# Slices 0 and 1 of two feed-forward down stages: parts stored in DRAM, and adding DMAs in place of read-add-write windows

## The chip, the cores and the metric

The kernel runs on all 8 cores of one Trainium2 chip; every core works on its own 1024 of the 8192 positions, and the cores exchange nothing. The time is that of the slowest core, in microseconds of the device.

## The reference, cut to what matters

One layer with a residual stream h (8192 positions x 2048 channels, float32). What the change touches are the two SwiGLU feed-forward blocks, each with 5632 inner channels, at the start of the layer and near its end:

```
h = x
h = h + 0.5 * (silu(rmsnorm(h, g1) @ w_gate1) * (rmsnorm(h, g1) @ w_up1)) @ w_down1
... mixer (spatial gating and convolution), output projection ...
h = h + 0.5 * (silu(rmsnorm(h, g2) @ w_gate2) * (rmsnorm(h, g2) @ w_up2)) @ w_down2
h = h + sigmoid(rmsnorm(h, g3) @ w_ple_gate) * (p @ w_ple_proj)
out = rmsnorm(h, g4)
```

## The kernel before, in words

Everything is channel-major: a tile is 128 channels by 512 positions, and a core's positions are two halves, A and B. In the first block ("f1") a further 32 positions ahead of the core's own (the halo, H) are computed too; of A and B the first 16 columns ride along with H in one 64-column product (`down_h`, `glu_h`), so that the large matmuls there have 496 columns; in the second block ("f2") they have 512.

A feed-forward block is worked in three slices of its inner channels (16, 16 and 12 chunks of 128; `SLICES`). Each slice is a gate and up stage (`strassen`: pairs j of gate and up weights, 7 Strassen products of 8 matmuls for each of the two) and then a down stage. Slices 0 and 1 have Strassen down stages, too (`down_strassen`): 8 units q, each 7 products of 8 matmuls into four PSUM banks, in the order 2, 5, 1, 4, 3, 7, 6; two units in turn use banks 0 to 3 and 4 to 7. A unit gives two chunks (l = 0, 1) of both halves, four tiles of the residual. Units are counted through as n = 8 i + q. Slice 2's down stage is plain, and adds to a residual that is then wholly in SBUF (`resident` loads it).

In the down stages of slices 0 and 1 the residual doesn't fit in SBUF: it lies in DRAM (`hsp`; for the first slice of f1 the input xT is read). SyncE's program (`windows`, L2038) streams it through two SBUF windows of four tiles each: `win_in` loads a tile (256 KB, L2028), VectorE adds to it, `win_out` stores it (L2035), and only when that store has landed (L2050) is the tile for unit n + 2 loaded into the same place. VectorE's waits for a load are `arrived`; in f1 it waits for all four tiles at the start of a unit, since `halo_down` (L1464) writes their first columns.

VectorE's part of a unit is ten large operations: four Strassen sums on two scratch tiles P and Q (L1499, L1507, L1512, L1519; each 128 x 512 or 128 x 496, float32), and six `residual` operations (L1486, half of a source added to a window's tile). Between them it makes the five weight sums of the unit after (`w_sum`; L1313, L1315, L1317, L1322, L1327, each 128 x 1024 bf16). ScalarE's part is one copy of a bank to P (L1024). TensorE's product 2 waits for the weight sum L1322 of its unit, product 3 for L1499, product 6 for L1512.

Weights come as 1 MB tiles of bf16 (read as 2 MB of float32, converted in flight) on GpSimd's DMA queue (L2008), in a fixed order, into a ring with five places in these blocks; a place is free again when its tile's last reader on TensorE is done, for a pair's tile that is product 5, the fourth of seven. So the tiles of pair j + 2 (up) and j + 3 (gate) are asked for in pair j. GpSimd also waits in this order for everything that its program puts between the loads.

The heart of VectorE's unit, as a sample:

```
e.tensor_tensor(Q[:, lo:], ps[:, b, lo:], P[:, lo:], ALU.subtract)
arrived(A, 1)
residual(A, 1, ps[:, b, lo:])
```

Of the kernel before, what the change touches and what calls it, by code (L numbers as in the profile page):

```python
# [11 lines left out]
D = 2048  # L12
FF = 5632
T = 1024
TN = 512
# [199 lines left out]
def build_nc():  # L215
# [22 lines left out]
    hspv = hsp.rearrange("p (x k n) -> p x k n", x=2, n=TN)  # L238
    oTv = oT.rearrange("(k p) n -> p k n", p=128)
# [148 lines left out]
    hw_in = [sem("hw_in%d" % i) for i in range(8)]  # L388
    hw_out = [sem("hw_out%d" % i) for i in range(8)]
# [541 lines left out]
    def act_prog(e):  # L931
# [81 lines left out]
        def down_copy(s, i, q):  # L1013
            lo = HE if s == "f1" else 0
            n, u = 8 * i + q, q % 2
            use = (s, "DP", n)
            was = tmps.holder[u]
            tmps.holder[u] = use
            tmps.holder[2 + u] = (s, "DQ", n)
            if was is not None:  # L1020
                freed = marks.freed.get(("tmp", was), (g_ok, 1))
                e.wait_ge(freed[0], freed[1])
            e.wait_ge(mm_ok, at(mm_ok, (s, "D", 2, n)))
            e.activation(tP[u][:, lo:], ps[:, 4 * u, lo:], AF.Copy).then_inc(s4_ok, ev(s4_ok, (s, "D", n)))  # L1024

        def ffn(s, nxt):
            halo = s == "f1"
            for i in range(3):
# [189 lines left out]
    def dve_prog(e):  # L1218
# [250 lines left out]

        def down_strassen(s, i, q):  # L1470
# [14 lines left out]
            def residual(x, l, src):  # L1485
                return e.scalar_tensor_tensor(w[:, x, l, lo:], src, 0.5, w[:, x, l, lo:], ALU.mult, ALU.add)  # L1486

            def arrived(x, l):
                v = hw_in[4 * u + 2 * x + l]
                e.wait_ge(v, 16 * at(v, (s, n, x, l)))  # L1490

            if s == "f1":
                for x in (A, B):
                    for l in range(2):
                        arrived(x, l)
# [3 lines left out]
            e.tensor_tensor(P[:, lo:], P[:, lo:], ps[:, b + 1, lo:], ALU.add).then_inc(  # L1499
                st_ok, ev(st_ok, (s, "D", n, "r")))  # L1500
            following(7)
            if q == 7:
# [4 lines left out]
            e.tensor_tensor(Q[:, lo:], ps[:, b, lo:], P[:, lo:], ALU.subtract).then_inc(  # L1507
                st_ok, ev(st_ok, (s, "D", n, "q")))
            arrived(A, 1)
            residual(A, 1, ps[:, b, lo:]).then_inc(h_ok, ev(h_ok, (s, i, A, 2 * q + 1), [("bank", (s, "D", 2, n))]))  # L1510
            e.wait_ge(st_ok, at(st_ok, (s, "D", n, "q")))
            e.tensor_tensor(Q[:, lo:], Q[:, lo:], ps[:, b + 2, lo:], ALU.add).then_inc(  # L1512
                st_ok, ev(st_ok, (s, "D", n, "q1")))
            following(6)
            if q == 7:
                next_pair(6, 0)
                next_pair(6, 1)
            e.wait_ge(mm_ok, at(mm_ok, (s, "D", 3, n)))
            e.tensor_tensor(P[:, lo:], ps[:, b + 1, lo:], P[:, lo:], ALU.subtract).then_inc(  # L1519
                st_ok, ev(st_ok, (s, "D", n, "p")))  # L1520
            arrived(B, 0)
            residual(B, 0, ps[:, b + 1, lo:]).then_inc(h_ok, ev(h_ok, (s, i, B, 2 * q), [("bank", (s, "D", 5, n))]))
            arrived(A, 0)
            e.wait_ge(st_ok, at(st_ok, (s, "D", n, "q1")))
            residual(A, 0, Q[:, lo:]).then_inc(st_ok, ev(st_ok, (s, "D", n, "h11")))
# [6 lines left out]
            e.wait_ge(st_ok, at(st_ok, (s, "D", n, "h11")))  # L1532
            residual(A, 0, ps[:, b + 3, lo:]).then_inc(h_ok, ev(h_ok, (s, i, A, 2 * q), [("bank", (s, "D", 7, n))]))
            arrived(B, 1)
            e.wait_ge(st_ok, at(st_ok, (s, "D", n, "p")))
            residual(B, 1, P[:, lo:]).then_inc(
                st_ok, ev(st_ok, (s, "D", n, "h22"), [("tmp", (s, "DP", n)), ("tmp", (s, "DQ", n))]))
# [4 lines left out]
            e.wait_ge(st_ok, at(st_ok, (s, "D", n, "h22")))  # L1542
            residual(B, 1, ps[:, b + 2, lo:]).then_inc(
                h_ok, ev(h_ok, (s, i, B, 2 * q + 1), [("bank", (s, "D", 1, n))]))
# [3 lines left out]
        def ffn(s, vi, nxt, vn):  # L1548
            halo = s == "f1"
            lo = HE if halo else 0  # L1550
            for i in range(3):
# [43 lines left out]
                for x, q in down_units(i, halo):  # L1595
# [10 lines left out]
                    for l in range(2):  # L1606
# [6 lines left out]
                        if i == 2 and x == B and dc >= 6:  # L1613
                            if dc == 6:
                                for v in hw_out[4:8]:
# [293 lines left out]
    def pool_prog(e):  # L1909
        e.dma_start(out=wmT[:, :, :], in_=wsT_d.rearrange("p (g i) -> p g i", i=128)).then_inc(wm_ld, 16)  # L1910
        p_start = before.index(order.index(("f2e", 0)))
        def sums(s, x, lo, hi):
# [44 lines left out]
        for t, (name, j) in enumerate(order):  # L1957
# [50 lines left out]
            e.dma_start(out=ring[:, place[t], 0:nk_of(t) * 256], in_=wd[name][j]).then_inc(w_ld[place[t]], 16)  # L2008
        sums("fin", B, 2, 4)
# [4 lines left out]
    def sp_prog(e):  # L2014
# [10 lines left out]
        def win_in(s, n, x, l):  # L2025
            q, v = n % 8, hw_in[4 * (n % 2) + 2 * x + l]
            of = xTv[:, 2 * q + l, x * TN:x * TN + TN] if s == "f1" and n < 8 else hspv[:, x, 2 * q + l, :]
            e.dma_start(out=win(s, n % 2)[:, x, l, :], in_=of).then_inc(v, 16 * ev(v, (s, n, x, l)))  # L2028

        def win_out(s, n, x, l):  # L2030
            i, q, v = n // 8, n % 8, hw_out[4 * (n % 2) + 2 * x + l]
            e.wait_ge(h_ok, at(h_ok, (s, i, x, 2 * q + l)))
            if s == "f1":
                e.wait_ge(hh_ok, at(hh_ok, (s, i, q)))
            e.dma_start(out=hspv[:, x, 2 * q + l, :], in_=win(s, n % 2)[:, x, l, :]).then_inc(  # L2035
                v, 16 * ev(v, (s, n)))

        def windows(s):  # L2038

            e.wait_ge(xn_ok, at(xn_ok, (s, B, NDC - 1)))  # L2040
            for n in range(2):
                for x, l in ((A, 1), (B, 0), (A, 0), (B, 1)):
                    win_in(s, n, x, l)
            for n in range(16):
                for two in (((A, 1), (B, 0)), ((A, 0), (B, 1))):
                    for x, l in two:
                        win_out(s, n, x, l)
                    for x, l in two:
                        v = hw_out[4 * (n % 2) + 2 * x + l]
                        e.wait_ge(v, 16 * at(v, (s, n)))  # L2050
                        if n + 2 < 16:
                            win_in(s, n + 2, x, l)
# [16 lines left out]
        windows("f1")  # L2069
# [29 lines left out]
        windows("f2")  # L2099
# [106 lines left out]
```

## Time and profile before

| what | value |
|---|---|
| median of 3 runs | 3049.1 us (3043.02, 3049.1, 3290.07) |
| profiled execution | 3040.63 us, its span 3039.1 us |
| spans of the 8 cores | 3029.9 to 3039.1 us |
| TensorE busy | 2909.8 us (96% of the span) |
| VectorE busy | 1912.6 us (63%) |
| ScalarE, GpSimd busy | 479.6 us (16%), 359.8 us (12%) |
| DMA, GpSimd's queue | 54.1% of 16 engines' span |
| DMA, SyncE's queue | 13.0% of 16 engines' span |

Matmuls are pipelined, so TensorE's busy share overstates its use; what counts is where it sits idle and for whom. The profile's page and all views quoted are of core 1, the slowest. The run of 3290.07 us is disturbed and left out of comparisons. In a timeline, a line in brackets at the end gives the idle time before the instruction and who ended it.

### The profile page before, as it was taken

How to read it: one execution, taken by the hardware profiler on the slowest of the kernel's cores; microseconds unless marked ns; L12 is line 12 of the kernel's file. 1: busy time of each engine (PE TensorE's matmuls, PEld its weight loads, DVE VectorE, ACT ScalarE, POOL GpSimd, SP SyncE). 2: the span in 40 equal slices, each digit the busy share in tenths (PEclk: the TensorE clock that was granted, in tenths of full speed). 3: DMA queues.
4: the chain of work that ended last, by engine and by line, in shares of the span. 5: the costliest groups of instructions: out<-in, count | busy, mean ns of one | idle time of the engine just before them, and what ended most of it. 6: DMA issues, size and time to landing. Idle time of an engine off the chain costs nothing.

```text
span 3039.1 us, 49467 instructions; the slowest of 8 cores (3029.9 to 3039.1 us)
## 1 busy us (share of the span) xinstructions
PE 2909.8 (96%) x17753; PEld 1375.9 (45%) x17753; DVE 1912.6 (63%) x2983; ACT 479.6 (16%) x813; POOL 359.8 (12%) x453
## 2 busy tenths in 40 slices
PE   5999899989999999999999999999997999899997
PEld 2554355444544444444444444444443444344445
DVE  2477566866646887841788842256775777566467
ACT  2111011101112121030012030121100110011233
POOL 0000000000023031110022110220000000000431
PEclk9999999999999999999999999999999999999999
DMA  8545754476477768889859999855467646764643
GB/s 195 106 86 118 189 138 84 95 191 159 84 202 162 130 123 142 148 149 153 146 112 162 148 163 200 187 125 119 93 138 189 128 84 135 183 140 98 149 79 112
DMA packets 97517, 421.39 MB, mean 139 GB/s; under 512 B 12416, under 2 KB 16768, under 8 KB 58240
## 3 DMA queue, kind: packets, MB, share of 16 engines
q0 software_dynamic: 40880, 291.26, 54.1%
q1 hardware_dynamic: 56400, 126.97, 13.0%
q8 instruction: 148, 2.42, 0.3%
q14 instruction: 89, 0.73, 0.1%
HBM read 650.72 MB, written 58.72 MB: 233 GB/s over the span
## 4 chain that ended last, share of the span: by engine, by line
PE 76%; DMA 14%; DVE 5%; issue 3%; SPq 1%; ACT 0%; DVEq 0%; POOL 0%; POOLq 0%; ACTq 0%
PE ps L528 33%; PE ps L598 29%; PE ps L788 7%; DMA hsp<-h 6%; DMA hsp<-low 5%; PE ps L719 4%; DMA low<-xT 1%; PE ps L757 1%; DMA ring<-f1g 1%; DVE h L1226 1%; DMA h<-hsp 1%; DVE low L1226 1%; SPq L2028 1%; SPq L2035 0%; PE ps L653 0%
## 5 line engine op out<-in xcount | busy, mean ns | idle before, releaser
L528 PE MATMUL ps<-low,ring 128*128 128x512 bf16 (+1 forms) x4032 | 764.8, 348 | 2.8 <-DVE low L1715 2.8
L528 PEld LDWEIGHTS ps<-low,ring 128*128 128x128 bf16 x4032 | 347.5, 98 | 396.4 <-issue 16.2
L598 PE MATMUL ps<-low,ring 128*128 128x512 bf16 x1920 | 419.1, 379 | 2.1 <-DVE ring L1322 1.3
L598 PE MATMUL ps<-h,ring 128*128 128x496 bf16 x1824 | 388.4, 372 | 0.1
L1690 DVE SCALAR_TENSOR_TENSOR h<-low,dww_sb,h 128x512 f32<-128x512 bf16 x480 | 362.9, 820 | 0.0
L598 PEld LDWEIGHTS ps<-low,ring 128*128 128x128 bf16 x1920 | 187.5, 98 | 230.0 <-issue 4.9
L598 PEld LDWEIGHTS ps<-h,ring 128*128 128x128 bf16 x1824 | 177.0, 98 | 199.4 <-issue 1.3
L528 PE MATMUL ps<-h,ring 128*128 128x496 bf16 (+2 forms) x1024 | 203.5, 354 | 16.0 <-DVE h L1226 9.7
L653 PE MATMUL ps<-low,ring 128*128 128x496 bf16 x640 | 148.1, 385 | 30.0 <-DVE tmp L1499 28.0
L653 PE MATMUL ps<-h,ring 128*128 128x512 bf16 x640 | 147.1, 390 | 27.8 <-DVE ring L1322 26.9
L528 PEld LDWEIGHTS ps<-h,ring 128*128 128x128 bf16 x1024 | 100.7, 99 | 111.3 <-issue 24.2
L1920 POOL TENSOR_TENSOR rs<-rs,sq 128x512 f32<-128x512 f32 x105 | 126.0, 1200 | 200.2 <-ACT sq L949 197.0
L1765 DVE TENSOR_TENSOR tmp<-tmp,ps 128x512 f32<-128x512 f32 x32 | 22.0, 687 | 160.4 <-PE ps L788 160.4
L2008 POOL DMA_DIRECT2D ring<-win x96 | 51.8, 541 | 543.4 <-PE ps L528 382.7
L1381 DVE TENSOR_TENSOR tmp<-tmp,ps 128x512 f32<-128x512 f32 (+1 forms) x78 | 52.8, 678 | 97.5 <-PE ps L598 97.5
L528 PE MATMUL ps<-ring,low 128*128 128x512 bf16 x512 | 113.6, 379 | 0.0
L653 PEld LDWEIGHTS ps<-h,ring 128*128 128x128 bf16 x640 | 63.0, 100 | 111.5 <-issue 43.1
L788 PE MATMUL ps<-h,ring 128*128 128x512 bf16 x512 | 113.1, 379 | 0.0
L788 PE MATMUL ps<-low,ring 128*128 128x512 bf16 x512 | 112.8, 379 | 0.0
L653 PEld LDWEIGHTS ps<-low,ring 128*128 128x128 bf16 x640 | 61.3, 100 | 107.6 <-issue 48.5
L1124 ACT ACTIVATE tmp<-ps 128x512 f32<-128x512 f32 x64 | 37.8, 598 | 325.9 <-PE ps L528 325.8
L719 PE MATMUL ps<-h,ring 128*128 128x512 bf16 x384 | 83.2, 379 | 0.0
(194 smaller groups left out, 3163.2 us busy)
## 6 DMA issues: line engine op xcount, KB each, us to landing
ring<-win POOLq DMA_DIRECT2D x96, 1024.0 KB, 10.4
ring<-f1g POOLq DMA_DIRECT2D x22, 1024.0 KB, 11.5
ring<-f1u POOLq DMA_DIRECT2D x22, 1024.0 KB, 9.7
ring<-f2g POOLq DMA_DIRECT2D x22, 1024.0 KB, 12.1
ring<-f2u POOLq DMA_DIRECT2D x22, 1024.0 KB, 9.7
ring<-f1d POOLq DMA_DIRECT2D x16, 1024.0 KB, 10.4
hsp<-h SPq DMA_DIRECT2D x64, 256.0 KB, 7.2
hsp<-low SPq DMA_DIRECT2D x64, 256.0 KB, 6.4
```

The costliest lines, as they stand in the source:

```text
L528: ins = e.matmul(out, lhs(k), rhs(k), start=(first and k == 0), stop=(k == nk - 1), skip_group_check=True)
L598: ins = e.matmul(ps[:, b, lo:], w[:, k, :], xo[:, k, lo:], start=(k == 0 and m in (4, 3, 1, 6)), stop=(k == 7), skip_group_check=True)
L653: ins = e.matmul(ps[:, b, lo:], w[:, k, :], go[:, k, lo:], start=(k == 0 and m in (2, 5, 1, 7)), stop=(k == 7), skip_group_check=True)
L719: ins = e.matmul(ps[:, b, lo:], wt[:, k, l * 128:(l + 1) * 128], gbuf[:, k, x, lo:], start=(k == 0), stop=(k == nk - 1), skip_group_check= ...
L757: ins = e.matmul(ps[j * CR:(j + 1) * CR, CONV_BANKS[i], :], dg[p][rows, d, k, :], z_view(p, c)[rows, 2 + k:2 + k + TN], start=(k == 0), st ...
L788: ins = e.matmul(ps[:, b, :], wt[:, k, l * 128:(l + 1) * 128], src[:, k, :], start=(k == 0), stop=(k == NDC - 1), skip_group_check=True)
L1124: e.activation(tmp[:, i, :], ps[:, banks.where[use], :], AF.Sigmoid).then_inc(gate_ok, ev(gate_ok, use, [("bank", use)]))
L1226: e.scalar_tensor_tensor(xr(s, x, dc), hs[s][:, x, dc, :], vecs[:, vi, dc:dc + 1], rs[:, x, :], ALU.mult, ALU.mult).then_inc(xn_ok, ev(xn_ ...
L1381: e.tensor_tensor(tP[g][:, lo:], tP[g][:, lo:], ps[:, 2 + g, lo:], ALU.add).then_inc(st_ok, ev(st_ok, (s, j, "r", g)))
L1690: ins = e.scalar_tensor_tensor(R1[:, c, :], z[:, 2 + k:2 + k + TN], dww[:, c, k:k + 1], R1[:, c, :], ALU.mult, ALU.add)
L1920: e.tensor_tensor(rs[:, x, :], rs[:, x, :], sq[:, sqs.where.get((s, x, dc), 0), :], ALU.add).then_inc(sum_ok, ev(sum_ok, (s, x, dc), [("sq ...
L2008: e.dma_start(out=ring[:, place[t], 0:nk_of(t) * 256], in_=wd[name][j]).then_inc(w_ld[place[t]], 16)
```

## The change

The down stages of slices 0 and 1 no longer read the residual. ScalarE writes two of a unit's four tiles (`part`: half of banks 4u and 4u + 1) and VectorE the two others (`half_of`) into the same two SBUF windows; in f1 ScalarE also writes the first 16 columns (`edges`). VectorE's large operations of a unit fall from ten to six. SyncE (`store_parts`) stores each half of a window as one DMA of 512 KB into a new DRAM tensor `dsp`, one for each slice. GpSimd (`add_to_h`) issues, behind the weight loads of four pairs of the next gate and up stage, eight DRAM to DRAM DMAs of 1 MB that add `dsp` into `hsp`. For the first slice of f1 `hsp` must hold x first: SyncE copies it there with eight 1 MB DRAM to DRAM DMAs once xn is complete. The diff, cut to its core:

```
 def down_copy(s, i, q):                                    # ScalarE
-            e.activation(tP[u][:, lo:], ps[:, 4 * u, lo:], AF.Copy)
+            e.activation(tP[u][:, lo:], ps[:, 4 * u, lo:], AF.Copy, scale=0.5)
+        def window_free(s, n, x):
+            if n > 1:
+                v = stored[2 * (n % 2) + x]
+                e.wait_ge(v, 16 * at(v, (s, n - 2)))
+        def part(s, i, q, x, l):
+            n, b = 8 * i + q, 4 * (q % 2) + (0 if x == A else 1)
+            e.wait_ge(st_ok, at(st_ok, (s, "D", n, "q" if x == A else "p")))
+            window_free(s, n, x)
+            e.activation(win(s, q % 2)[:, x, l, lo:], ps[:, b, lo:], AF.Copy, scale=0.5)
+        def edges(s, i, q):
+            e.wait_ge(mm_ok, at(mm_ok, (s, "dh", i, q)))
+            for x in (A, B):
+                window_free(s, n, x)
+                e.activation(win(s, q % 2)[:, x, :, 0:HE], down[:, :, e0:e0 + HE], AF.Copy, scale=0.5)
...
+                    if halo:
+                        edges(s, i, 0)
                     for q in range(8):
                         down_copy(s, i, q)
+                        part(s, i, q, A, 1)
+                        part(s, i, q, B, 0)
+                        if halo and q < 7:
+                            edges(s, i, q + 1)
 def down_strassen(s, i, q):                                # VectorE
-            if s == "f1":
-                (arrived of all four tiles)
-                halo_down(s, i, q, w, 0)
+            if s == "f1":
+                halo_sum(s, i, q)
             e.wait_ge(mm_ok, at(mm_ok, (s, "D", 5, n)))
             e.wait_ge(s4_ok, at(s4_ok, (s, "D", n)))
-            e.tensor_tensor(P[:, lo:], P[:, lo:], ps[:, b + 1, lo:], ALU.add)
+            half_of(P, b + 1, ALU.add, P)
             following(7)
-            e.tensor_tensor(Q[:, lo:], ps[:, b, lo:], P[:, lo:], ALU.subtract)
-            arrived(A, 1)
-            residual(A, 1, ps[:, b, lo:])
-            e.tensor_tensor(Q[:, lo:], Q[:, lo:], ps[:, b + 2, lo:], ALU.add)
+            half_of(Q, b, ALU.subtract, P)
             following(6)
+            half_of(Q, b + 2, ALU.add, Q)
-            e.tensor_tensor(P[:, lo:], ps[:, b + 1, lo:], P[:, lo:], ALU.subtract)
-            arrived(B, 0)
-            residual(B, 0, ps[:, b + 1, lo:])
-            arrived(A, 0)
-            residual(A, 0, Q[:, lo:])
+            half_of(P, b + 1, ALU.subtract, P)
             following(2)
             following(5)
-            residual(A, 0, ps[:, b + 3, lo:])
-            arrived(B, 1)
-            residual(B, 1, P[:, lo:])
+            window_free(A)
+            half_of(w[:, A, 0, :], b + 3, ALU.add, Q)
             following(1)
-            residual(B, 1, ps[:, b + 2, lo:])
+            window_free(B)
+            half_of(w[:, B, 1, :], b + 2, ALU.add, P)
 def pool_prog(e):                                          # GpSimd
+        def adds_of(s):
+            for i in range(2):
+                for k, (j, g) in enumerate((j, g) for j in pairs(s, i + 1)[2:6] for g in "gu"):
+                    yield (s + g, j), (i, k % 2, k // 2)
+        def add_to_h(s, i, x, q):
+            if q == 0:
+                for u in range(2):
+                    e.wait_ge(stored[2 * u + x], 16 * at(stored[2 * u + x], (s, 8 * i + 6 + u)))
...
+            e.dma_start(out=hspv[:, x, 4 * q:4 * q + 4, :], in_=dspv[i, :, x, 4 * q:4 * q + 4, :],
+                        accum_op=ALU.add, max_dma_last_dim=512)
...
             e.dma_start(out=ring[:, place[t], 0:nk_of(t) * 256], in_=wd[name][j])
+            if (name, j) in adds:
+                add_to_h(*adds[name, j])
 def sp_prog(e):                                            # SyncE
-        (win_in, win_out, windows)
+        def store_parts(s):
+            for n in range(16):
+                i, q = n // 8, n % 8
+                for x in (A, B):
+                    e.wait_ge(part_ok, at(part_ok, (s, n, x)))
+                    e.wait_ge(h_ok, at(h_ok, (s, i, x, 2 * q + x)))
+                    e.dma_start(out=dspv[i, :, x, 2 * q:2 * q + 2, :], in_=win(s, n % 2)[:, x, :, :])
+            (waits for the last four stores)
+            for x in (A, B):
+                e.wait_ge(summed_in[x], 16 * at(summed_in[x], (s, 1, 3)))
-        windows("f1")
+        e.wait_ge(xn_ok, at(xn_ok, ("f1", B, NDC - 1)))
+        for q in range(4):
+            for x in (A, B):
+                e.dma_start(out=hspv[:, x, 4 * q:4 * q + 4, :],
+                            in_=xTv[:, 4 * q:4 * q + 4, x * TN:x * TN + TN])
+        store_parts("f1")
...
-        windows("f2")
+        store_parts("f2")
```

## Rows read from the trace of the kernel before

**Rows 1.** The page: busy time by engine, and the chain that ended last by line.

```profile
PE 2909.8 (96%) x17753; PEld 1375.9 (45%) x17753; DVE 1912.6 (63%) x2983; ACT 479.6 (16%) x813; POOL 359.8 (12%) x453
PE ps L528 33%; PE ps L598 29%; PE ps L788 7%; DMA hsp<-h 6%; DMA hsp<-low 5%; PE ps L719 4%; DMA low<-xT 1%; PE ps L757 1%; DMA ring<-f1g 1%; DVE h L1226 1%; DMA h<-hsp 1%; DVE low L1226 1%; SPq L2028 1%; SPq L2035 0%; PE ps L653 0%
```

**Rows 2.** Timeline of TensorE, f2's two down stages: start, length, instruction, idle before.

```profile
2229.71 7.07 PE L653 MATMUL ps<-h,ring 128*128 128x512 bf16 x32
...
2242.43 8.79 PE L653 MATMUL ps<-h,ring 128*128 128x512 bf16 x40
...
2254.70 8.79 PE L653 MATMUL ps<-h,ring 128*128 128x512 bf16 x40
...
2301.57 10.69 PE L653 MATMUL ps<-h,ring 128*128 128x512 bf16 x40 [8.81 <-DVE ring L1322]
...
2346.41 7.07 PE L598 MATMUL ps<-low,ring 128*128 128x512 bf16 x32
...
2540.88 7.07 PE L653 MATMUL ps<-h,ring 128*128 128x512 bf16 x32
...
2658.80 7.07 PE L598 MATMUL ps<-low,ring 128*128 128x512 bf16 x32
```

**Rows 3.** Timeline of TensorE, f1's two down stages.

```profile
267.76 3.51 PE L653 MATMUL ps<-low,ring 128*128 128x496 bf16 x16
...
280.66 3.51 PE L653 MATMUL ps<-low,ring 128*128 128x496 bf16 x16
...
293.55 3.51 PE L653 MATMUL ps<-low,ring 128*128 128x496 bf16 x16
...
391.31 7.07 PE L598 MATMUL ps<-h,ring 128*128 128x496 bf16 x32
...
592.94 3.51 PE L653 MATMUL ps<-low,ring 128*128 128x496 bf16 x16
...
714.03 7.07 PE L598 MATMUL ps<-h,ring 128*128 128x496 bf16 x32
```

**Rows 4.** Timeline of VectorE in the same stages.

```profile
352.43 0.29 DVE L1464 SCALAR_TENSOR_TENSOR low<-ps,low 128x32 f32<-128x32 f32 x2 [7.14 <-DMA low<-xT]
...
2300.13 0.69 DVE L1486 SCALAR_TENSOR_TENSOR low<-tmp,low 128x512 f32<-128x512 f32 x1 [8.70 <-DMA low<-hsp]
```

**Rows 5.** SyncE's window stores (line L2035) and ScalarE's copy.

```profile
DMA to landing us min/median/max: 2.0/6.9/15.3
361.92 0.59 ACT L1024 ACTIVATE tmp<-ps 128x496 f32<-128x496 f32 x1 [16.43 <-PE ps L653]
```

**Rows 6.** The page: DMA queues, bytes in DRAM.

```profile
q0 software_dynamic: 40880, 291.26, 54.1%
q1 hardware_dynamic: 56400, 126.97, 13.0%
HBM read 650.72 MB, written 58.72 MB: 233 GB/s over the span
```

**Rows 7.** Windows: length, busy time by engine, clock, DMA share, GB/s.

```profile
3.00:20.00 17.00, 6.02 (x12) 1.26 (x12) 0.48 (x1) 7.85 (x13) 0.00 (x0) 1.00 1.00 269
391.30:593.00 201.70, 201.65 (x1378) 101.65 (x1377) 140.34 (x233) 29.91 (x54) 8.46 (x16) 1.00 0.50 103
```

**Rows 8.** Timelines of GpSimd and TensorE in f1's second gate and up stage.

```profile
405.81 0.53 POOL L2008 DMA_DIRECT2D ring<-f1u  x1 [16.61 <-PE ps L598]
...
423.51 2.03 PE L528 MATMUL ps<-xnh,ring 128*128 128x64 bf16 x64
```

**Rows 9.** Timelines of SyncE, GpSimd and TensorE near f1's first Strassen pair.

```profile
95.13 1.75 SPq L2028 DMA_DIRECT2D h<-xT  x4
...
108.03 0.53 POOL L2008 DMA_DIRECT2D ring<-f1g  x1 [41.97 <-PE ps L528]
...
138.53 0.53 POOL L2008 DMA_DIRECT2D ring<-f1u  x1 [14.20 <-PE ps L528]
...
148.93 2.03 PE L528 MATMUL ps<-xnh,ring 128*128 128x64 bf16 x64 [2.38 <-DMA ring<-f1u]
```

More of the change, by code:

```diff
@@ L387, in build_nc @@
     gs_ok = sem("gs_ok")
-    hw_in = [sem("hw_in%d" % i) for i in range(8)]
-    hw_out = [sem("hw_out%d" % i) for i in range(8)]
+    summed_in = [sem("summed_in%d" % x) for x in range(2)]
+    x_hsp = [sem("x_hsp%d" % x) for x in range(2)]
+    part_ok = sem("part_ok")
+    stored = [sem("stored%d" % i) for i in range(4)]
     hh_ok = sem("hh_ok")
@@ L1468, in halo_down, with halo_sum @@
                 hh_ok, ev(hh_ok, (s, i, q), [("bank", use)]))
+        def halo_sum(s, i, q):
+            use = (s, "dh", i, q)
+            e.wait_ge(part_ok, at(part_ok, (s, 8 * i + q, H)))
+            down = ps[:, banks.where.get(use, 0), 0:2 * HW].rearrange("p (k n) -> p k n", n=HW)
+            e.scalar_tensor_tensor(hh[:, 2 * q:2 * q + 2, :], down[:, :, 0:HN], 0.5, hh[:, 2 * q:2 * q + 2, :],
+                                   ALU.mult, ALU.add).then_inc(hh_ok, ev(hh_ok, (s, i, q), [("bank", use)]))
         def down_strassen(s, i, q):
@@ L1483, in next_pair, with half_of, window_free @@
                 w_sum(("p", s, pairs(s, i + 1)[0], g), m)
[L1485 to L1490, printed above, removed]
+            def half_of(out, bank, op, other):
+                return e.scalar_tensor_tensor(out[:, lo:], ps[:, bank, lo:], 0.5, other[:, lo:], ALU.mult, op)
+            def window_free(x):
+                if n > 1:
+                    v = stored[2 * u + x]
+                    e.wait_ge(v, 16 * at(v, (s, n - 2)))
             if s == "f1":
-                for x in (A, B):
-                    for l in range(2):
-                        arrived(x, l)
-                halo_down(s, i, q, w, 0)
+                halo_sum(s, i, q)
             e.wait_ge(mm_ok, at(mm_ok, (s, "D", 5, n)))
             e.wait_ge(s4_ok, at(s4_ok, (s, "D", n)))
-            e.tensor_tensor(P[:, lo:], P[:, lo:], ps[:, b + 1, lo:], ALU.add).then_inc(
-                st_ok, ev(st_ok, (s, "D", n, "r")))
+            half_of(P, b + 1, ALU.add, P).then_inc(st_ok, ev(st_ok, (s, "D", n, "r")))
             following(7)
@@ L1506, in down_strassen @@
             e.wait_ge(st_ok, at(st_ok, (s, "D", n, "r")))
-            e.tensor_tensor(Q[:, lo:], ps[:, b, lo:], P[:, lo:], ALU.subtract).then_inc(
-                st_ok, ev(st_ok, (s, "D", n, "q")))
-            arrived(A, 1)
[L1510 to L1513, printed above, removed]
+            half_of(Q, b, ALU.subtract, P).then_inc(st_ok, ev(st_ok, (s, "D", n, "q")))
             following(6)
@@ L1614, in ffn @@
                             if dc == 6:
-                                for v in hw_out[4:8]:
+                                for v in stored[2:4]:
                                     e.wait_ge(v, 16 * at(v, (s, 15)))
@@ L2023, in sp_prog @@
         e.dma_start(out=dww[:, :, :], in_=dww_d.rearrange("p (c k) -> p c k", k=CW)).then_inc(cst, 16)
[L2025 to L2032, printed above, removed]
-            if s == "f1":
[L2034 to L2043, printed above, removed]
-            for n in range(16):
[L2045 to L2052, printed above, removed]
+        def store_parts(s):
+            for n in range(16):
+                i, q = n // 8, n % 8
+                for x in (A, B):
+                    v = stored[2 * (n % 2) + x]
+                    e.wait_ge(part_ok, at(part_ok, (s, n, x)))
+                    e.wait_ge(h_ok, at(h_ok, (s, i, x, 2 * q + x)))
+                    e.dma_start(out=dspv[i, :, x, 2 * q:2 * q + 2, :], in_=win(s, n % 2)[:, x, :, :]).then_inc(
+                        v, 16 * ev(v, (s, n)))
+            for n in (14, 15):
+                for v in stored[2 * (n % 2):2 * (n % 2) + 2]:
+                    e.wait_ge(v, 16 * at(v, (s, n)))
+            for x in (A, B):
+                e.wait_ge(summed_in[x], 16 * at(summed_in[x], (s, 1, 3)))
         def resident(s, to, js):
```

46 lines of the change are left out of this document (32 added, 14 removed).

## The prediction

> **What bounds the kernel now.** I read the busy line of the page first: TensorE is busy for 96% of the span, so only stretches in which it waits can be won. The chain of waits in the same group names them: 6% and 5% of the chain run through the stores `hsp<-h` and `hsp<-low`, which belong to the windows of the Strassen down stages [rows 1]. The timeline of TensorE then shows how. In f2 a unit that nothing disturbs takes 2254.70 - 2242.43 = 12.27 us, but later in the stage TensorE sits idle for 8.81 us ahead of one unit, put down to a weight sum of VectorE [rows 2]. VectorE's timeline says who was really late: it had sat for 8.70 us until the DMA of a residual tile had landed, and the weight sum was queued behind that wait; in f1 it sits for 7.14 us at the start of a unit, likewise for a DMA [rows 4]. So these stages run at the pace of the round trip store, landing, load, landing of a window, and this begins after the first few units, whose windows were loaded ahead.
>
> **The change, part by part.**
>
> **Waits for residual tiles go.** What a stage takes without them is worked out from undisturbed units. f2: the first unit takes 2242.43 - 2229.71 = 12.72, the others 12.27, in all 12.72 + 7 x 12.27 = 98.6. The two stages take 2346.41 - 2229.71 = 116.7 and 2658.80 - 2540.88 = 117.9 [rows 2]; they can lose 18.1 and 19.3. f1: a unit takes 293.55 - 280.66 = 12.89 with its 32 halo matmuls, and the last has 64 instead, 0.93 more: 8 x 12.89 + 0.93 = 104.05. The stages take 391.31 - 267.76 = 123.55 and 714.03 - 592.94 = 121.09 [rows 3]; they can lose 19.5 and 17.0. Sum: **-73.9 us**. The small stalls of the pairs just behind the stages I leave where they are.
>
> **VectorE's four operations fewer** (each about 0.69 [rows 4]) gain nothing more, because an undisturbed unit already holds TensorE's pace with ten. They only add slack: with these and five weight sums of the same length it has 11 operations for 12.27 us.
>
> **ScalarE's copies** are two more of 0.59 us a unit and in f1 two small ones; it idles 16.43 us between copies [rows 5], and that idle time hides them. They do put waits ahead of the next `down_copy`: `edges` of unit n + 1 writes the window of unit n - 1 and waits for both its stores. The second of these is asked for about 1.5 us into unit n; `down_copy` of n + 1 is due 12.89 + 1.7 = 14.6 us into it, and TensorE's products 4 and 3 wait for that copy. A landing below about 12.5 us is therefore free; those of before take 6.9 in the median and 15.3 at most [rows 5]. A 512 KB store is twice as long in data but there is half the window traffic. I take 1 us for the whole kernel; the ends are 0 and 14 late units of f1 by 15.3 - 12.5 = 2.8, that is 39 us.
>
> **Copying x to hsp** (8 x 1 MB, asked for from about 95 on) meets weight loads that come just in time: before, TensorE already waited 2.38 us for the tile asked for at 138.53, and four loads are asked for from 108.03 to 138.53 [rows 9]. A weight load occupies the engines for 0.50 x 201.7 / 16 = 6.3 us (16 loads in that window [rows 7]). With the engines busy all along, the fourth lands at 95.3 + C + 4 x 6.3 + 2 = 122.5 + C for copies of C in all, against 148.8 before, so that C above 26 costs. The x loads, with the same 2 KB rows, ran at 269 GB/s with the engines at full share [rows 7]: C = 8.4 MB / 269 = 31. Take **+5 us**. The ends: 0, if the copies go as SyncE's queue in the mean (126.97 MB in 13.0% of 3039 us, 321 GB/s [rows 6], C = 26), and +14, if bytes read and written both count: 709 MB in the queues' 67% of the span are 348 GB/s [rows 6], C = 48, of which only about half gets ahead of the loads.
>
> **The adding DMAs** stand in the weights' own queue, behind the loads of four pairs, each two loads and two adds. No row shows one. Its occupancy X has as lower end a plain 1 MB transfer, 1.05 MB / 321 = 3.3 us, and as upper end all its memory bytes, 3.15 MB / 348 = 9.1 us [rows 6]. I take two reads for each write at the queue's rate, **6.5 us**, because the queue rate comes from packets of the same 2 KB. Is that late for anybody? Counted from the start of the stage, the first add can run from about 8.5 (last store asked for at 1.5, landing 6.9 later [rows 5]; GpSimd waits there, but its next load is due only at 405.81 - 391.31 = 14.5 [rows 3, 8]). From there the queue never runs dry, and the tile most pressed, the "up" tile of the sixth pair, has seven adds and six loads ahead of it: it lands at 8.5 + 7 X + 7 x 6.3 + 2 = 54.6 + 7 X. TensorE's halo product needs the third pair's tile at 423.51 - 391.31 = 32.2 [rows 3, 8], and the sixth's three pairs of 25.3 later, at 108.1. So X may be 7.6 in f1; in f2, where a pair takes (2540.88 - 2346.41) / 8 = 24.3 [rows 2] and VectorE is the first reader, about 7.3. At 6.5 the adds cost nothing, and only by 5 us of slack; each us of X beyond costs 7 us in each of four stages. Descriptors and issue on GpSimd (about 0.5 us for a load [rows 9]) lie in its idle time. SyncE's wait for all adds ahead of the resident loads ends near 110 us of a stage of 150, and the loads behind it wait for the last pair anyway: 0.
>
> On X the Trainium skill speaks on both sides, and I weigh it against these bounds. Collectives: The Full Stack, section "The bandwidth ceiling: the fold count and why AG ≠ RS ≠ AR", has the add itself free, and the second source read as the price, nearly a halved rate (1.93); by it X is 2 x 3.3, and the sum below stands. HBM Reference, section "Specifications (TRN2)", lets two cores share about 716 GB/s; estimated by it, an add that moves 3.15 MB takes 8.8 us, and the sum would be that of the first rival. No row here decides between them.
>
> **Sum**: 3040.6 - 73.9 + 5 + 1 = 2972.7 against the profiled execution. The undisturbed runs shown lie at 3043.0 and 3049.1, that is 2 to 8 above it, so that a median of **2977 us** is forecast, 2.4% below 3049.1.
>
> **The rivals.**
>
> **Memory bytes count** (about 3037). Reads and writes together fill the memory, X = 9.1, C = 48. The adds are then late by 7 x (9.1 - 7.5) = 11 a stage, 45 in all, and the copies cost 14: 3040.6 - 73.9 + 45 + 14 + 1 = 3027, as a median about 3031; with the stores slowed a little, up to 3040. For it: all 8 cores add at the same time, and the x loads reached just 269 GB/s. Against it: the share of 0.50 in a gate and up stage [rows 7] leaves half of the engines' time free, and the prefetch of two and a half pairs swallows the first four adds whatever they cost up to 9. Chance 0.27.
>
> **The adds block the weights' queue** (about 3170, slower). A packet of an add reads its destination, and writes it only then; if the engine doesn't overlap such packets well, X is twice 7 or more. Place: the up tiles of the fourth to sixth pair, read by `glu_h` and the weight sums. With X = 14 it is 7 x (14 - 7.5) = 45 us a stage, 182 in all: 3040.6 - 73.9 + 182 + 14 + 1 = 3164, with the 2 to 8 about 3170. The kernel is slower by over 2% once X passes about 12. For it: nothing in the trace shows an add, and it is behind one on the same queue that each weight load stands. Against it: the queue works through 291.26 / 1.05 = 278 loads of 147 packets each in 54.1% of the span, 5.9 us a load, with no gap between packets to be seen [rows 6]. The Trainium skill (DMA: Bandwidth & Descriptors, section "Two DMAs through the same engine are not ordered") tells of a second read-modify-write that read stale data right behind the first, which would mean overlapping packets, and speaks against this rival. Chance 0.13.
>
> **The stores take the loads' place** (about 3010). `edges` or `window_free` waits for landings over 12.5 us, and the down stages keep half of their stalls: -37 instead of -74. Chance 0.08. A further 0.04 for the down stages gaining little, because something else than the residual's arrival holds them; the undisturbed first units speak against it.
>
> **How the numbers follow.** The forecast has 0.48. Its own range is 2963 (nothing of the copies shows) to 2993 (some of them and a little of the adds). For 8 in 10 it must reach over the memory rival and the stores: **2960 to 3042**. Two per cent, about what a measurement of this kernel can tell from no change, is 61 us, or below 2988. Faster by more: nearly all of the forecast's 0.48 and a little of the stores' case, 0.49. Slower by more, over 3110: most of the blocking rival and a worse form of the memory one, 0.13. Within 2%: 0.38.
>
> **What would show it.** In the changed profile: units of 12.3 and 12.9 us through all four down stages, with no idle time on TensorE put down to weight sums or to product 3's sum, shows the first step; a stage of 98.6 or 104 us. The landing of adds less than about 9 us behind their turn, and the DMA share in the four middle pairs near 0.50 + 13 / 25.3 = 1.0 but with TensorE at full, shows X. TensorE idle for DMA of `f1u` or `f2u` tiles in the fifth and sixth pair would show X above 7.5, and at 139 to 155 us a wait of 7 instead of 2.4 the copies. ScalarE waiting for DMA ahead of `edges` would show the stores. I am wrong if an add takes over 8 us, or if the stages keep their length.

## The result, and the profile after

The changed kernel takes **3062.3 us** (median of all six runs) where the kernel before takes 3047.9 in the same comparison. In some executions of either kernel one die or both run some per cent longer at a lower granted clock; the ratios and all times from here on leave such executions out, and in the last experiment the views are of a core of the other die. The medians are then 3061.3 and 3044.8 us, the ratio is 1.0053, and its 95% interval 1.0036 to 1.0071. The change makes the kernel 0.5% slower, and the time lies outside the range of 2960 to 3042. The profiled execution took 3060.63 us with a span of 3059.1 on its slowest core, 20.0 us more than the span of before.

The lengths of the four down stages, from the starts of their first matmul and of the next stage's first in the timelines of TensorE; those of before are worked out from [rows 2, 3]:

```
stage of              before    changed
f1, slice 0           123.55     102.11
f1, slice 1           121.09     102.11
f2, slice 0           116.70      97.21
f2, slice 1           117.92      97.21
```

In the groups by line of the changed kernel (line, engine, operation, tiles, count, busy us, mean ns, idle us before them and its releaser) the down stages' matmuls have next to no idle time left; before, these two groups waited 58 us. The lines of before stand first (L653), those of the changed kernel behind them (L657):

```profile
L653 PE MATMUL ps<-low,ring 128*128 128x496 bf16 x640 | 148.1, 385 | 30.0 <-DVE tmp L1499 28.0 <-issue 1.1
L653 PE MATMUL ps<-h,ring 128*128 128x512 bf16 x640 | 147.1, 390 | 27.8 <-DVE ring L1322 26.9 <-DVE tmp L1499 0.7
...
L657 PE MATMUL ps<-h,ring 128*128 128x512 bf16 x640 | 141.1, 379 | 0.7 <-DVE tmp L1531 0.7
L657 PE MATMUL ps<-low,ring 128*128 128x496 bf16 x640 | 139.1, 372 | 0.0
```

The stages lost more than this idle time, since matmuls ran slower behind the waits: the window of f1's first down stage had a granted clock of 0.94 before and has 1.00 now (length, busy time by engine, clock, DMA share, GB/s; before first):

```profile
267.76:391.31 123.55, 109.07 (x737) 52.79 (x736) 77.46 (x150) 5.58 (x10) 4.22 (x8) 0.94 0.73 176
...
280.85:382.96 102.11, 102.11 (x738) 52.23 (x737) 61.08 (x107) 16.22 (x42) 4.23 (x8) 1.00 0.68 151
```

So the waits that the change aimed at are gone, and the four stages are 80.6 us shorter. Waits came back elsewhere. The waits of TensorE in the changed kernel (us in all, times, longest):

```profile
PE ps L532 <- DMA ring<-f1u: 48.2, 8, 7.5
PE ps L602 <- DVE h L1434: 32.4, 6, 7.8
```

The first is the halo product waiting for an "up" weight tile. The second looks like VectorE, but VectorE itself waited; this is its weight sum L1352 (the sum for product 6 of the next pair), the first reader of a tile:

```profile
  DMA ring<-f2u: 66.0, 7
  DMA ring<-f1u: 34.4, 8
```

Both are the DMA of up tiles. Where it happens is seen in f1's stage behind the first down stage, first in windows, then in the timeline of TensorE:

```profile
400.00:425.00 25.00, 25.00 (x176) 12.56 (x174) 16.48 (x27) 3.85 (x7) 4.23 (x4) 1.00 1.19 134
425.00:450.00 25.00, 17.49 (x113) 9.06 (x111) 11.57 (x19) 2.40 (x4) 3.82 (x4) 0.89 1.13 125
475.00:500.00 25.00, 18.60 (x136) 10.54 (x137) 11.61 (x19) 2.06 (x4) 3.60 (x4) 0.86 1.14 127
525.00:550.00 25.00, 25.00 (x176) 12.72 (x175) 16.22 (x28) 3.85 (x7) 1.06 (x2) 1.00 0.53 99
```

```profile
448.01 3.46 PE L532 MATMUL ps<-xnh,ring 128*128 128x64 bf16 x64 [7.51 <-DMA ring<-f1u]
...
481.40 3.57 PE L532 MATMUL ps<-xnh,ring 128*128 128x64 bf16 x64 [6.51 <-DMA ring<-f1u]
...
513.86 3.57 PE L532 MATMUL ps<-xnh,ring 128*128 128x64 bf16 x64 [5.22 <-DMA ring<-f1u]
```

While the adds run, the DMA engines' share is 1.13 to 1.19 (it adds up the time that the packets took, and packets that overlap count twice, so that it can pass 1), and TensorE stalls once a pair, at the halo product; when they end, the share is back at 0.53 and the stalls are gone. In the windows with a stall the granted clock is 0.86 to 0.89, a mean of its two levels, 2.4 GHz (1.00) and 1.2, and after a stall the 64 halo matmuls take 3.5 us instead of the 2.03 of [rows 8]. GpSimd's timeline gives the pace, 16.4 to 16.7 us for one load and one add:

```profile
440.10 2.08 POOL L1962 DMA_DIRECT2D hsp<-dsp  x1 [13.95 <-issue]
441.29 1.48 POOL L2061 DMA_DIRECT2D ring<-f1g  x1
456.81 2.10 POOL L1962 DMA_DIRECT2D hsp<-dsp  x1 [14.04 <-PE ps L602]
458.00 1.51 POOL L2061 DMA_DIRECT2D ring<-f1u  x1
473.23 2.08 POOL L1962 DMA_DIRECT2D hsp<-dsp  x1 [13.73 <-PE ps L602]
```

And at the start, where the copies of x meet loads that come just in time, the single wait of 2.38 us [rows 9] has become two:

```profile
142.60 3.57 PE L532 MATMUL ps<-xnh,ring 128*128 128x64 bf16 x64 [5.35 <-DMA ring<-f1u]
...
159.81 3.57 PE L532 MATMUL ps<-xnh,ring 128*128 128x64 bf16 x64 [6.26 <-DMA ring<-f1u]
```

The whole account, from the starts of the stages on the slowest core of each (core 1 before, core 5 now):

```
                                            before    changed    difference
start to f1's first Strassen pair           139.69     145.99       +6.3
f1's first five pairs                       128.07     134.86       +6.8
four down stages                            479.26     398.64      -80.6
f1, 8 pairs behind slice 0                  201.63     227.06      +25.4
f2, 8 pairs behind slice 0                  194.47     215.29      +20.8
f1's slice 2, mixer, to f2's slice 0       1515.68    1537.37      +21.7
f2's slice 2 to the end                     380.3      399.9       +19.6
sum                                                                +20.0
```

### The profile page after: what moved, and what is told of

Same layout as the page of the kernel before. It is cut to its first block, busy times and chain, and to the rows that moved or that the text cites. A ratio compares the mean times of both kernels' runs of the same rounds, so it can differ in the third digit from the quotient of the medians.

```text
span 3059.1 us, 49060 instructions; the slowest of 8 cores (3025.9 to 3059.1 us)
## 1 busy us (share of the span) xinstructions
PE 2916.6 (95%) x17753; PEld 1390.2 (45%) x17753; DVE 1835.7 (60%) x2823; ACT 519.7 (17%) x909; POOL 430.0 (14%) x485
## 3 DMA queue, kind: packets, MB, share of 16 engines
q0 software_dynamic: 106928, 324.82, 67.1%
HBM read 659.10 MB, written 100.66 MB: 248 GB/s over the span
## 4 chain that ended last, share of the span: by engine, by line
PE 76%; issue 11%; DMA 7%; DVE 4%; POOL 2%; ACT 0%; SPq 0%; DVEq 0%; POOLq 0%; ACTq 0%
PE ps L532 33%; PE ps L602 18%; PE ps L657 12%; PE ps L792 7%; PE ps L723 4%; DMA ring<-f1u 3%; DMA ring<-f2u 1%; POOL hsp L1962 1%; PE ps L761 1%; DMA low<-xT 1%; DMA ring<-f1g 1%; DMA dsp<-h 1%; DVE h L1263 1%; DVE low L1263 1%; POOL ring L2061 0%
## 5 line engine op out<-in xcount | busy, mean ns | idle before, releaser
L532 PEld LDWEIGHTS ps<-low,ring 128*128 128x128 bf16 x4032 | 347.2, 98 | 396.5 <-issue 16.1
L602 PE MATMUL ps<-low,ring 128*128 128x512 bf16 x1920 | 418.1, 379 | 0.0
L602 PEld LDWEIGHTS ps<-low,ring 128*128 128x128 bf16 x1920 | 187.8, 98 | 226.7 <-issue 0.4
L602 PEld LDWEIGHTS ps<-h,ring 128*128 128x128 bf16 x1824 | 178.5, 99 | 202.2 <-issue 6.1
L1531 DVE SCALAR_TENSOR_TENSOR tmp<-ps,tmp 128x496 f32<-128x496 f32 (+1 forms) x128 | 84.1, 678 | 146.4 <-PE ps L657 146.4
L532 PEld LDWEIGHTS ps<-h,ring 128*128 128x128 bf16 x1024 | 100.5, 99 | 110.4 <-issue 23.9
L657 PE MATMUL ps<-h,ring 128*128 128x512 bf16 x640 | 141.1, 379 | 0.7 <-DVE tmp L1531 0.7
L657 PE MATMUL ps<-low,ring 128*128 128x496 bf16 x640 | 139.1, 372 | 0.0
L1352 DVE TENSOR_TENSOR Cc<-ring 128x1024 bf16<-128x1024 bf16 x110 | 73.3, 684 | 100.4 <-DMA ring<-f2u 66.0
L1962 POOL DMA_DIRECT2D hsp<-dsp x32 | 67.1, 2097 | 421.4 <-PE ps L602 265.1
L532 PE MATMUL ps<-xnh,ring 128*128 128x64 bf16 (+1 forms) x1920 | 72.0, 201 | 48.2 <-DMA ring<-f1u 48.2
L792 PE MATMUL ps<-h,ring 128*128 128x512 bf16 x512 | 113.1, 379 | 0.0
L602 PE MATMUL ps<-low,Cc 128*128 128x512 bf16 x320 | 82.1, 415 | 32.4 <-DVE h L1434 32.4
## 6 DMA issues: line engine op xcount, KB each, us to landing
ring<-f2u POOLq DMA_DIRECT2D x22, 1024.0 KB, 11.6
```

What stands on the lines that cost most here:

```text
L532: ins = e.matmul(out, lhs(k), rhs(k), start=(first and k == 0), stop=(k == nk - 1), skip_group_check=True)
L602: ins = e.matmul(ps[:, b, lo:], w[:, k, :], xo[:, k, lo:], start=(k == 0 and m in (4, 3, 1, 6)), stop=(k == 7), skip_group_check=True)
L657: ins = e.matmul(ps[:, b, lo:], w[:, k, :], go[:, k, lo:], start=(k == 0 and m in (2, 5, 1, 7)), stop=(k == 7), skip_group_check=True)
L792: ins = e.matmul(ps[:, b, :], wt[:, k, l * 128:(l + 1) * 128], src[:, k, :], start=(k == 0), stop=(k == NDC - 1), skip_group_check=True)
L1352: ins = e.tensor_tensor(out, w21, w11, ALU.subtract)
L1531: return e.scalar_tensor_tensor(out[:, lo:], ps[:, bank, lo:], 0.5, other[:, lo:], ALU.mult, op)
```

## Experiments

Theory 1: the adding DMAs occupy the DMA engines far longer than forecast, and make the weight tiles behind them late. Rivals: something else in the change; GpSimd, which sits for some 14 us between its issues; the number of packets; a slow-down of loads wherever an add stands beside them.

**Without the adds.** The parts of slices 0 and 1 are then missing from the residual.

```
-                add_to_h(*adds[name, j])
+                pass
```

> The changed kernel without its 32 adding DMAs and without SyncE's waits for them, so that the parts of slices 0 and 1 are never added to the residual. Theory 1 (the adds occupy the DMA engines about 10 us each and make the weight tiles late): the four gate and up stages behind a Strassen down stage return to the length of before (201.6 us and 194.5 us for the two that have 8 pairs), all DMA waits but those near 140 us go, and the time is 3062 - 87 = about 2975 us. Rival (the slower stages come from something else in the change, such as ScalarE's copies or the x copy): at least half of the loss stays, over 3020 us.

Measured: 2974.1 us (the runs are 2972.8, 2974.1 and 2994.0), a ratio of 0.9778 (0.9684 to 0.9872). All four stages went back: 201.4, 193.4, 1514.1 and 380.2 us. The 87.5 us of loss belong to the adds; against this run itself the changed kernel's four stages are 90.5 us longer. The first five pairs take 136.2 us here too, so that loss is another's. The stage of 8 pairs, in f1:

```profile
385.70:587.10 201.40, 201.40 (x1377) 101.67 (x1376) 137.52 (x228) 29.94 (x54) 8.46 (x16) 1.00 0.53 91
```

Its 16 loads occupy the engines for 0.53 x 201.4 = 106.7 us, 6.7 each. This is the base line for what follows.

**Plain copies in the adds' places.** The parts overwrite the residual instead of being added.

```
             e.dma_start(out=hspv[...], in_=dspv[...],
-                        accum_op=ALU.add, max_dma_last_dim=512)
+                        max_dma_last_dim=512)
```

> The changed kernel with the adding DMAs turned into plain DRAM to DRAM copies of the same tiles, rows, queue and places: the parts overwrite the residual instead of being added to it. If the second read is what an add costs, a copy occupies the engines about half as long as an add (5 us against 10), the loads are no longer late, and the time is near that without adds, 2975 to 2985 us. If the cost is the number of packets or of descriptors on GpSimd's queue, whatever they do, the time stays near 3060 us.

Measured: 2971.7 us, a single run, so that the stages carry the argument: 201.4 and 193.4 us. Nothing is late. The same window here:

```profile
384.30:585.70 201.40, 201.40 (x1378) 101.66 (x1377) 137.50 (x228) 29.90 (x54) 17.98 (x24) 1.00 0.76 133
```

Eight copies occupy (0.76 - 0.53) x 201.4 = 46 us, **5.8 us each** (6.0 by the same reading in f2's stage, 0.80 against 0.55 of 193.4 us). It isn't the bytes stored, the queue or the place that makes an add late. What is left is what an add does beyond a copy, and its packets, which are more and smaller.

**Longer rows.** An add of 1 MB in rows of 512 elements makes (106928 - 40880) / 32 = 2064 packets, by the queue's count in the changed kernel and in [rows 6]; that is about 512 bytes a packet, a quarter of its row. A copy in the same rows makes only (49584 - 40880) / 32 = 272.

```
-                        accum_op=ALU.add, max_dma_last_dim=512)
+                        accum_op=ALU.add, max_dma_last_dim=2048)
```

> The changed kernel with the adding DMAs cut into rows of 2048 elements instead of 512 (max_dma_last_dim). With 512 the trace has some 2064 packets for each add of 1 MB, 512 bytes each. If the packets' number makes the add slow, rows four times as long make the add 6.5 us or less in place of about 10, and the kernel goes to 2975 to 2990 us. If the add is bound by its reads and the memory whatever the rows, the time stays within 5 us of 3062.

Measured: 3056.7 us, a ratio of 1.0038 (1.0018 to 1.0057), no gain that the intervals tell apart. The packets did fall:

```profile
q0 software_dynamic: 57776, 324.82, 66.3%
```

(57776 - 40880) / 32 = 528 an add, a quarter. GpSimd changed, too. Ahead of its adds it sat idle for 118.0 us on "issue" in the changed kernel, and here for 15.0; it now issues a load and its add back to back:

```profile
428.96 1.07 POOL L2061 DMA_DIRECT2D ring<-f1g  x1
429.49 1.84 POOL L1962 DMA_DIRECT2D hsp<-dsp  x1
461.56 0.55 POOL L2061 DMA_DIRECT2D ring<-f1u  x1 [30.23 <-PE ps L602]
462.10 1.31 POOL L1962 DMA_DIRECT2D hsp<-dsp  x1
```

Yet the stages of 8 pairs take 225.4 and 212.6 us. So two rivals fall with one run: neither the packets' number nor GpSimd's issue sets the pace. My expectation named the first as a likely cause, and missed.

**The copies of x, later.** Two experiments. The first holds each copy behind product 5 of a pair:

```
         for q in range(4):
             for x in (A, B):
+                e.wait_ge(mm_ok, at(mm_ok, ("f1", "M", 5, 3 + q, x)))
```

> The changed kernel with the eight copies of x to hsp held back, one behind each product 5 of f1's pairs 3 to 6, instead of all at once from 95 us on. Theory: the copies made the first Strassen pairs wait for weights; the first pair starts at 139.7 instead of 146.0 us, the stage of five pairs takes 128 instead of 134.9 us, and the kernel gains 10 to 13 us, 3050 us. Rival: held back copies meet the same just-in-time loads later and gain under 3 us.

Measured: 3053.8 us, ratio 1.0028 (1.0014 to 1.0042), 7.5 us below the changed kernel and not 10 to 13. The first pair starts at 138.6, but the five pairs take 132.7 us where 128 were expected, and TensorE waits for an up tile three times in them (2.1, 2.5 and 0.5 us) where it did once before. Product 5 is where GpSimd asks for two weight tiles, the first of them at 155.1 us, 0.4 behind the first copy; that the copies collide with these is argued from the better place below. For the second experiment, with the place moved, see "Spread adds" below.

**Adds spread.** One add behind each of eight loads in 8 pairs, in place of eight in four pairs; in the stages of 6 pairs, four behind gate loads and four behind slice 2's down tiles; a semaphore for each piece.

```
+            one = [(s + "g", j) for j in range(10, 16)] + [(s + "d", 8), (s + "d", 10)]
+            two = [(s + "g", j) for j in range(18, 22)] + [(s + "e", j) for j in (0, 2, 3, 4)]
...
+                e.wait_ge(summed_in[x][q], 16 * at(summed_in[x][q], (s, 1, q)))
                 e.dma_start(out=to[:, x, 4 * q:4 * q + 4, :], in_=hspv[:, x, 4 * q:4 * q + 4, :])
```

> The changed kernel with its adds spread: one behind each of six gate loads and two down loads in the stages of 8 pairs, and in the stages of 6 pairs four behind gate loads and four behind the loads of slice 2's down tiles; each 4-chunk piece has its own semaphore, and a resident load waits for its own piece alone. An add and a load took 16.4 us together with the engines full, so an add is about 10 us. Theory (the DMA engines' time is short only where two adds stand beside two loads): a pair then has 2 x 6.3 + 10.1 = 22.7 us of DMA in 25.3 (24.3 in f2); the stages of 8 pairs return from 227.1 and 215.3 to about 202 and 195 us, the others lose at most 5 us each, and the time is 3062 - 46 - 35 = about 2980 us. Rival (an accumulating DMA slows the loads beside it by more than its share, wherever it stands): the stages of 8 pairs stay over 212 and 205 us, and the time stays over 3030 us.

Measured: 2997.0 us, ratio **0.9837** (0.9819 to 0.9855). The stages of 8 pairs are back at 202.1 and 193.4 us, with the adds in them:

```profile
384.70:586.80 202.10, 201.55 (x1377) 101.60 (x1376) 137.59 (x228) 29.89 (x54) 25.80 (x24) 1.00 0.95 133
```

0.95 x 202.1 - 106.7 = 85 us, **10.7 us an add**, with TensorE busy throughout. The same reading gives more in f2's stage, (1.02 - 0.55) x 193.4 / 8 = 11.4:

```profile
2307.90:2501.30 193.40, 193.40 (x898) 87.70 (x897) 137.51 (x220) 28.56 (x47) 25.82 (x24) 1.00 1.02 140
```

and 11.6 in both stages of the variant below (0.99 and 1.03). The pace in the full stretch of the changed kernel gives less, 16.4 - 6.7 = 9.7. An add is thus worth 9.7 us as time in the queue and 10.7 to 11.6 as packet time, which counts overlaps twice. The rival (loads suffer wherever an add stands) falls. The time missed the forecast of 2980 by 17 us. f2's last part, from slice 2 to the end, still takes 397.8 us (380.2 without adds), and f1's slice 2 to f2's slice 0 takes 1521.8 (1514.1). In the variant with spread adds and later copies the loss at the end is one wait, for a down tile of slice 2, behind six pairs in which the DMA share was 1.06:

```profile
2584.00:2729.00 145.00, 145.00 (x673) 65.73 (x672) 94.80 (x150) 21.81 (x36) 21.53 (x19) 1.00 1.06 149
...
PE ps L724 <- DMA ring<-f2e: 16.6, 1, 16.6
```

Six pairs of 24.2 us haven't the DMA time for eight adds: 12 x 6.7 + 8 x 10.7 = 166 us in 145. I had allowed 5 us for it.

**Spread adds, and the copies behind product 3**, two at a time, where the pair has not asked for its loads yet (the first copies start at 174.4 us, the loads behind them at 183.4).

```
         for q in range(4):
+            e.wait_ge(mm_ok, at(mm_ok, ("f1", "M", 3, 4 + q, 0)))
             for x in (A, B):
```

> As the spread adds, with the copies of x to hsp in four lots of two, each behind product 3 of f1's pairs 4 to 7, where no weight load is under way. If the copies at 95 us cost the first Strassen pairs 13 us and this place is free, it is 11 to 13 us faster than with the spread adds alone, about 2968 us; the rival, that the copies collide with loads wherever they stand, gives under 5 us.

Measured: 2984.6 us, ratio **0.9796** (0.9780 to 0.9811), 12.4 us below the spread adds alone, as forecast; the 2968 misses by the same 17 us as the 2980 that it was worked out from. The first pair starts at 139.5 and the five pairs take 129.8 us. The copies cost what their place makes them cost: f1's first down stage starts at 267.8 without them (the kernel before), at 280.9 with the copies at 95 us (13.1 later), at 271.3 with them behind product 5 (3.5 later) and at 269.4 behind product 3 (1.6 later).

**Adding from SBUF, without the second tensor.** GpSimd stores each half window straight into hsp with an accumulating DMA; the plain stores, `dsp` and the DRAM to DRAM adds are gone. The copies of x stand behind product 3.

```
+        def add_to_h(s, n):
+            for x in (A, B):
+                v = stored[2 * (n % 2) + x]
+                e.wait_ge(part_ok, at(part_ok, (s, n, x)))
+                e.wait_ge(h_ok, at(h_ok, (s, i, x, 2 * q + x)))
...
+                e.dma_start(out=hspv[:, x, 2 * q:2 * q + 2, :], in_=win(s, n % 2)[:, x, :, :],
+                            accum_op=ALU.add, max_dma_last_dim=1024)
...
-            if (name, j) in adds:
-                add_to_h(*adds[name, j])
+            if before[t] is not None and order[before[t]][0] in ("f1d", "f2d"):
+                add_to_h(order[before[t]][0][0:2], order[before[t]][1])
```

> GpSimd stores each half window of a down unit straight into hsp with an accumulating DMA (512 KB, source in SBUF, rows of 1024 elements), behind the load that takes the unit's own weight place; dsp, its plain stores and the DRAM to DRAM adds are gone; the copies of x wait for product 3 of pairs 4 to 7. If an add's price is its second source read, 1 MB costs about 9 to 10 us here too: 6.3 + 9.5 = 15.8 us of DMA in a unit of 12.3 to 12.9, so that a down stage of 8 units grows from 98 and 104 us to about 110 to 125, and the gate and up stages return to 201.6 and 194.5: 2972 + 4 x 15 = about 3030 us. If the DRAM source is what makes it slow, an add from SBUF costs 5 us and all stages are undisturbed, 2960 to 2970 us.

Measured: 2963.2 us (two runs, 2962.8 and 2963.6), ratio **0.9726** (0.9703 to 0.9749): faster than the kernel before by 2.7%, and than every other version. The views below are of core 0. f2's first down stage takes 97.2 us with adds in it, and f1's first 104.5; the window of f2's is shown first for this kernel, then, in the next fence, for the variant without adds:

```profile
2190.47:2287.68 97.21, 96.44 (x440) 43.66 (x448) 60.90 (x99) 14.96 (x25) 22.51 (x22) 1.00 0.99 141
```

```profile
2203.30:2300.50 97.20, 96.91 (x449) 43.67 (x448) 60.90 (x99) 14.99 (x25) 4.23 (x8) 1.00 0.75 159
```

With plain stores the stage occupies the engines for 72.9 us, with adds for 96.2. Less the 8 loads of 6.7, a MB costs 2.4 us stored and **5.3 us added**; in f1's stages the same reading gives 2.0 (0.68 of 102.1 us) and 6.8 (1.03 of 104.5). That fits the expectation's second branch, and not its first, which had 9 to 10 us and 3030 us. These adds also differ from the others in size (512 KB) and place, so the lower price is put down to the source in SBUF, and not shown to be that alone. There is just room: at 0.99 the stage has no DMA time left, and in f1 ScalarE's next copy came late three times (3.7 us in all on TensorE), because `edges` waited for the landing of an add. Two of the places in the timeline of TensorE:

```profile
351.65 3.51 PE L657 MATMUL ps<-low,ring 128*128 128x496 bf16 x16 [1.14 <-ACT tmp L1028]
...
366.28 3.51 PE L657 MATMUL ps<-low,ring 128*128 128x496 bf16 x16 [0.89 <-ACT tmp L1028]
```

and who waited for the adding stores on ScalarE, line L1054 being the copy in `edges`:

```profile
  ACT low L1054: 33.6, 11
  ACT h L1054: 29.5, 10
```

## Why the prediction was wrong

**The waits for residual tiles**: right in mechanism, and larger than said. The forecast was 73.9 us, and 80.6 came. The part that VectorE's four operations fewer "gain nothing more" was wrong by nearly all of the difference: a unit of f1 takes about 12.65 us and one of f2 12.08, not the 12.89 and 12.27 of undisturbed units before, some 0.2 us in each of 32 units. The traces show who held them. In an undisturbed unit of f2 before, VectorE works without a gap from the end of product 4 on, and the weight sum of the next unit (L1322) is the eighth operation in this row; it ends at 2254.55, and TensorE's next unit starts at 2254.70 [rows 2]. In the changed kernel the same sum (L1359) ends at 2272.44, and the next unit starts at 2274.19:

```profile
2249.67 0.69 DVE L1507 TENSOR_TENSOR tmp<-ps,tmp 128x512 f32<-128x512 f32 x1 [2.17 <-PE ps L653]
...
2253.87 0.68 DVE L1322 TENSOR_TENSOR ring<-ring 128x1024 bf16<-128x1024 bf16 x1
...
2271.76 0.68 DVE L1359 TENSOR_TENSOR ring<-ring 128x1024 bf16<-128x1024 bf16 x1
```

Three of the seven operations ahead of L1322 were `residual` ones, so the unit that the prediction took as TensorE's own pace was held by VectorE. TensorE's timeline names no idle time there, since the ends of matmuls are modelled: a group of 16 has a length of 3.62 us in both kernels, but the next unit started 3.65 us after the group's start before, and starts 3.45 after it now.

**ScalarE's copies and the stores**: right. The stores of 512 KB landed in 7.7 to 11.1 us, under the 12.5 that were free, and no down stage waited for them. GpSimd's first add did, and ran 10.7 us into f1's stage, not 8.5. The rival of the stores did not happen.

**Copying x**: right in place and kind, mis-sized. The term was +5 and measured 13. C was taken as 31 us at the rate of a load; DRAM to DRAM a plain copy costs 5.8 us a MB (measured in the adds' places), that is 46 us for eight, close to the upper end of 48, whose +14 nearly came.

**The adding DMAs: the step that failed.** The condition was right, the value was not. I put X at 6.5 us, as two passes at 3.3, "because the queue rate comes from packets of the same 2 KB". That 3.3 was the mean of SyncE's queue, whose DMAs all have SBUF on one side. The measured prices for 1 MB, as packet time of the 16 engines, are these:

```
stored from SBUF    2.0 to 2.4 us      copied DRAM to DRAM    5.8 to 6.0 us
added from SBUF     5.3 to 6.8 us      added DRAM to DRAM   10.7 to 11.6 us
```

The reason given for 3.3 did not hold either: an add's packets were of about 512 bytes, though packets of 2 KB gained nothing. In the same stage an add costs 1.84 times a copy in f1 and 1.88 times in f2. The Trainium skill (Collectives: The Full Stack, section "The bandwidth ceiling: the fold count and why AG ≠ RS ≠ AR") lays nearly a halved rate, 1.93, on the second source read; by that rule, the ratios of 1.84 and 1.88 come near. My factor of two was sound and was applied to the wrong base. That the second read is the cause, and not the adding itself, no run separates: both kinds of add read their destination.

Put X = 10.7 into the prediction's own formula and it gives the loss: 7 x (10.7 - 7.5) = 22.4 us a stage, 90 for four, against 87.5 measured. So close a match is in part luck, as X = 9.7 gives 62 and 11.6 gives 115. A firmer test is the sixth pair's up tile in f1: its halo product was due 108.1 us into the stage and began at 513.86 - 382.96 = 130.9, which makes X = 10.9 in 54.6 + 7 X, or 10.2 with the later first add and loads of 6.7. The kind of tile that is late (the up tile) and its first reader (the halo product in f1, the weight sum in f2) were as written; but TensorE waits from the fourth pair's tile on, where the prediction's signs named the fifth and sixth. The threshold of 7.3 to 7.6 fits, as copies of 6.0 were late for nobody, and no run lies close to it. With X at 10.7 and 13 us for the copies, the prediction's sum is 3040.6 - 73.9 + 90 + 13 + 1 = 3071, 10 above the changed kernel, of which the down stages' further 6.7 are the most.

**The rival "memory bytes count"** came nearest: its ends, X = 9.1 and C = 48, were too low and about right. Its range stopped at 3040 since I let 9.1, the sum of all bytes at the mean rate, stand as the upper end; the measured price is beyond it. By HBM Reference of the Trainium skill, section "Specifications (TRN2)", a core's share of the pair's 716 GB/s makes a copy 5.9 us, an estimate that the measured 5.8 meets, and an add 8.8, also an estimate, which the measured 10.7 exceeds. **The blocking rival** was wrong in its size, X = 14. GpSimd did sit for some 14 us between issues, perhaps for want of room for descriptors, which no run shows; but longer rows ended that with no gain.

What a better reading would have done: bound X above by something wider than the mean, since no row showed DRAM on both sides. The slack to the threshold was 1 us of X, against a factor of nearly three between the bounds, and each us beyond it cost 28 us. A forecast that leans on so thin a margin should have had its chance nearer to a third than to a half.

## What to carry to other kernels

A transfer moved from a critical stage to one that "has half its DMA time free" still has to fit by pair or unit, not by stage: eight adds in four pairs cost 20 to 26 us a stage, the same eight over eight pairs at most 1, and over six pairs 8 and 18. Price a DMA by both its ends, and an add at about twice the transfer with the same ends or more; an add whose source is already in SBUF was about half the price of one from DRAM, and saved the store as well. Bulk copies belong between the points at which the weight loads are asked for.

## What the runs showed of the hardware beyond that

- Rows of 512 elements make 2064 packets of an add of 1 MB, rows of 2048 make 528, and a copy in rows of 512 makes 272. Issue on GpSimd takes 2.1, 1.3 and 1.2 us, against 0.53 for a weight load.
- With 2064 packets an add, GpSimd sat for some 14 us between issues; with 528 it issued four DMAs in a row. The stages of 8 pairs took nearly as long, 225.4 and 212.6 us against 227.1 and 215.3.
- The page's count of bytes read in DRAM is the same for adds as for copies, 659.10 MB: the read of the destination, without which there is no sum, isn't in it.
